# One change to a two-block transformer kernel on one Trainium2 core: the order of the query tiles in the causal attention

## The chip, the cores and the metric

One core of a Trainium2 chip, with its engines: TensorE (PE), VectorE (DVE), ScalarE (ACT), GpSimd (POOL) and SyncE (SP), which issues the DMAs. The metric is the time of one launch on the device, in microseconds. Before the change it is 3773.17 us, the median of 3 runs.

## The reference

Two blocks, each with two layers, one after the other on a sequence of 512 tokens with 1024 features, all in float32. The first block has full attention, a gated spatial unit and a squared-ReLU MLP; nothing of it is changed. In each layer of the second block a mixer stands between two SwiGLU MLPs. It joins a pooling part with 12 heads of causal attention: 6 heads with 96 features a query and key (MLA), and 6 with 64 features and a forget gate whose cumulated logarithm is added to the logits (FOX). Cut to the attention:

```python
def one_block(args):                      # for i in range(4): 128 queries
    sc = einsum('bhqd,bhkd->bhqk', q_blk, k) * scale
    if log_decay_cum is not None:
        sc = sc + c_blk[..., :, None] - log_decay_cum[..., None, :]
    qpos = i * 128 + arange(128)
    sc = where(kpos[None, :] <= qpos[:, None], sc, -inf)
    p = softmax(sc, axis=-1)
    return einsum('bhqk,bhkd->bhqd', p, v)
out = lax.map(one_block, (arange(4), qb))
```

Query block i sees keys 0 to 128 (i + 1), so the four blocks of a head have 128, 256, 384 and 512 keys. They don't depend on each other.

## The kernel before, in words

The program is a list of stages, and every engine walks through the same list with its own instructions; semaphores alone tie them together. Nearly all of the time goes into linear stages, which stream weights from HBM, split each into a high and a low part (ScalarE L1211, VectorE L1529) and multiply three times (L748 to L750), so that the product is exact enough in float32.

The stage "attention" (`st.kind == "attention"`) occurs in two forms. With `st.first` it is the first block's; the change leaves that as it is. Without it, it is the causal attention of the second block, once in each of two layers: 12 heads by 4 query tiles, 48 units. `unit(st, u)` (L468) gives head `u // 4` and turn `u % 4`, and the turn is the query tile; `n_keys` (L458) gives its keys.

A unit u passes through these steps, each engine working in order of u:

- TensorE, `scores(u)` (L1106): three matmuls L1136 to L1138 (low by high, high by low, high by high) with the tile's queries as weights and all its keys moving, and L1139, which adds the mask to the last 128 keys. The result goes to one of four PSUM banks.
- VectorE L1971: the negated row maximum. ScalarE L1491: exp of the scores with that bias, and the sum of each row. VectorE L1977: the reciprocal of the sum, issued one unit later. GpSimd L2053: the probabilities are multiplied by it.
- TensorE, `turn_p` (L1155): a transpose for each 128 keys, three units behind the scores. ScalarE L1481 copies the result out of PSUM, in the same unit.
- TensorE, `values` (L1176): one float32 matmul for each 128 keys, five units behind the scores, which the trace records as two matmuls each.

So TensorE's order is scores(u), turn_p(u - 3), values(u - 5), and so on. ScalarE's is the copy of unit u - 3, the exponential of u, and behind a head's last tile, six units later, the copy-out L1266 of the finished head; of an odd head also the high part of the pair's result (L1270, which the trace shows as L1236), and VectorE subtracts the low part (L1964, shown as L1585). VectorE's order is maximum of u, reciprocal of u - 1, and the splits.

The splits: the scores of a head need its queries and keys as high and low parts. `prepares` (L496) places this at turn 1 of the head before: there ScalarE makes two high parts (L1250, shown as L1236) behind its exponential, and VectorE subtracts to get two low parts (L1594, shown as L1585) behind its maximum and reciprocal. The next head's first scores wait for them (L1125). For heads 6 and 7 there is one more of each, and GpSimd zeroes rows first. GpSimd does this, and the selector rows of heads 6 to 11 (L2060 to L2063), behind the last tile of a head. In the second head both engines also split two tiles of the pooling part (L1496, L1985).

Of the kernel before, what the change touches and what calls it, by code (L numbers as in the profile page):

```python
# [21 lines left out]
P = 128  # L22
# [79 lines left out]
def build_program(nc, a, out):  # L102
    from contextlib import ExitStack
    ctx = ExitStack()
    with ctx:
# [349 lines left out]
        ff_t = {"lat": [z[:, 2048:2560], z[:, 2560:3072]], "ctx": [z[:, 3072:3328], z[:, 3328:3584]]}  # L455
        ff_r = {"lat": [z[:, 3584:4096], z[:, 4096:4608]], "ctx": [z[:, 4608:4864], z[:, 4864:5120]]}

        def n_keys(st, qt):  # L458
            if st.first:
                return C + T if st.s == "lat" else C  # L460
            return (qt + 1) * P

        def key_groups(st, qt):

# [95 lines left out]
        with nc.Block() as block:  # L560
# [179 lines left out]
            def _(pe):  # L740
# [85 lines left out]
                for st in stages:  # L826
# [259 lines left out]
                    elif st.kind == "attention":  # L1086
                        if st.first:
                            pe.wait_ge(S["q_fin"], st.at("q_fin", 0))
                            pe.wait_ge(S["q_n"], st.at("q_n", 0))
                            pe.wait_ge(S["v_copied"], st.at("v_copied", 0))  # L1090
                        else:
                            pe.wait_ge(S["r_const"], 4)
                            pe.wait_ge(S["z_taken"], st.at("z_taken", 0))
                            pe.wait_ge(S["mla_qf"], st.at("mla_qf", 0))
                            pe.wait_ge(S["mla_qc"], st.at("mla_qc", 0))
                            pe.wait_ge(S["mla_kc"], st.at("mla_kc", 0))
                            pe.wait_ge(S["mla_vc"], st.at("mla_vc", 0))
                            pe.wait_ge(S["fox_vc"], st.at("fox_vc", 0))
                            pe.wait_ge(S["pool_t"], st.at("pool_t", 0))

                        if st.at("ao_copied", 0):
                            pe.wait_ge(S["ao_copied"], st.at("ao_copied", 0))
                        U = st.heads * st.nq
                        groups = all_groups(st)

                        def scores(u):  # L1106
                            hd, qt = unit(st, u)
                            n = n_keys(st, qt)
                            if u >= s_depth(st):

                                pe.wait_ge(S["p_exp"], st.at("p_exp", u + 1 - s_depth(st)))
                            dst = s_slot(st, u, n)
                            if st.first:
                                if qt == 0:

                                    pe.wait_ge(S["q_los"], st.at("q_los", hd))
                                    pe.wait_ge(S["k_los"], st.qk.at("k_los", 2 + 2 * (hd // 4)))
                                q = q_hl[:, hd % 2, qt * P:(qt + 1) * P]
                                for c0 in range(0, n, BANK):
                                    c1 = min(n, c0 + BANK)  # L1120
                                    nc.tensor.matmul(dst[:, c0:c1], q, k_hi[:, hd // 4, c0:c1], start=True, stop=False)
                                    mm = nc.tensor.matmul(dst[:, c0:c1], q, k_lo[hd // 4][:, c0:c1], start=False, stop=True)
                            else:
                                if qt == 0:
                                    pe.wait_ge(S["q_los"], st.at("q_los", 2 * hd))  # L1125
                                    if hd >= MLA_H:

                                        f = hd - MLA_H
                                        pe.wait_ge(S["sel_done"], st.at("sel_done", f + 1))
                                        if f < 2:  # L1130
                                            pe.wait_ge(S["c_rows"], st.at("c_rows", f + 1))
                                            pe.wait_ge(S["c_lo"], st.at("c_lo", f + 1))
                                r1 = MLA_D if hd < MLA_H else P
                                qh, ql, kh, kl = split2(hd)
                                t0, t1 = qt * P, (qt + 1) * P
                                nc.tensor.matmul(dst, ql[0:r1, t0:t1], kh[0:r1, 0:n], start=True, stop=False)  # L1136
                                nc.tensor.matmul(dst, qh[0:r1, t0:t1], kl[0:r1, 0:n], start=False, stop=False)
                                nc.tensor.matmul(dst, qh[0:r1, t0:t1], kh[0:r1, 0:n], start=False, stop=False)  # L1138
                                mm = nc.tensor.matmul(dst[:, n - P:n], ident_r[:], mask_r[:], start=False, stop=True)  # L1139
                            mm.then_inc(S["s_ready"], 1)  # L1140

                        def turn_p(v):

                            pe.wait_ge(S["p_norm"], st.at("p_norm", v + 1))
                            p = att_p(st, v, n_keys(st, unit(st, v)[1]))
                            for i, (w, kts) in enumerate(groups):
                                if w != v:
                                    continue
                                if i >= 2:

                                    act = on_act(st, i - 2)
                                    n = "pt_act" if act else "pt_dve"
                                    pe.wait_ge(S[n], st.at(n, copies(st, i - 1, act)))
                                for j, kt in enumerate(kts):
                                    mm = nc.tensor.transpose(bank(4 + i % 2)[:, j * P:(j + 1) * P], p[:, kt * P:(kt + 1) * P],  # L1155
                                                             ident)
                                mm.then_inc(S["p_turned"], 1)

                        def values(v):
                            hd, qt = unit(st, v)  # L1160
                            done = sum(w <= v for w, _ in groups)
                            for act in (True, False):
                                n = "pt_act" if act else "pt_dve"
                                if copies(st, done, act):
                                    pe.wait_ge(S[n], st.at(n, copies(st, done, act)))
                            if qt == 0 and hd >= 2:
                                pe.wait_ge(S["ao_copied"], st.at("ao_copied", hd - 1))
                            nk = n_keys(st, qt) // P
                            for kt in range(nk):
                                if st.first:  # L1170
                                    val = v_all[:, kt, :]
                                elif hd < MLA_H:
                                    val = v_mla[:, kt, P * (hd // 2):P * (hd // 2) + P]
                                else:
                                    val = zt(11 + (hd - MLA_H) // 2)[:, kt * P:(kt + 1) * P]
                                mm = nc.tensor.matmul(bank(6 + hd % 2)[:, qt * P:(qt + 1) * P], val,  # L1176
                                                      att_pt(st, v, kt * P, (kt + 1) * P), start=(kt == 0), stop=(kt == nk - 1))
                            mm.then_inc(S["pv_done"], 1)
                        for u in range(U + lag(st) + 2):
                            if u < U:  # L1180
                                scores(u)
                            if 0 <= u - lag(st) < U:
                                turn_p(u - lag(st))
                            if u - lag(st) - 2 >= 0:
                                values(u - lag(st) - 2)
                    elif st.kind == "store":
                        for t in range(TT):
                            for half in range(2):
                                i = 2 * t + half
                                if i == 0:  # L1190
                                    pe.wait_ge(S["y_ready"], KD)
                                if i >= 4:
                                    pe.wait_ge(S["y_copied"], i - 3)
                                for j in range(4):
                                    mm = nc.tensor.transpose(bank(i % 4)[:, j * P:(j + 1) * P],
                                                             x_lat[:, 4 * half + j, t * P:(t + 1) * P], ident)
                                mm.then_inc(S["y_turned"], 1)
# [910 lines left out]
```

## Time and profile before

| | before |
|---|---|
| median of 3 runs | 3773.17 us (3770.12 to 3774.13) |
| the profiled execution | 3771.62 us |
| its span, first to last instruction | 3769.8 us |
| mean granted TensorE clock | 0.965 |
| TensorE matmul busy | 3518.4 us (93%) |
| VectorE busy | 1872.9 us (50%) |
| ScalarE busy | 1195.4 us (32%) |
| GpSimd busy | 384.8 us (10%) |

The profile is one execution of the program on the chip. Busy times are sums over instructions; matmuls overlap in the pipeline and their ends are modelled, so two rows in sequence can overlap, and the start of the next row is the better mark of what one costs. A row of the timeline has the start in us from the span's start, the time in us, the engine, the line of the kernel with the operation, output and inputs with partitions and elements, and how many instructions are merged; in brackets the idle time of the engine before it and what ended it. A granted clock of 1.00 is 2.4 GHz, one of 0.50 is 1.2 GHz. The causal attention stages lie at about 2263 to 2357 us and 3243 to 3338 us.

### The profile page before, as it was taken

Reading aid. Unit: us, or ns where it says so; the run is one execution under the profiler, and the core shown is the slowest. Engines: PE = TensorE matmul, PEld = TensorE weight load, DVE = VectorE, ACT = ScalarE, POOL = GpSimd, SP = SyncE. Lnnn points to the kernel's source line nnn. Section 1 sums busy time; section 2 is a strip of 40 time slices with the busy share of each in tenths; the row PEclk is TensorE's granted clock in tenths of the full one; section 3 lists DMA queues with packets and bytes.
Section 4 is the critical chain, followed back from the end, with each engine's and each line's share of the span. In section 5 each row is a group of like instructions: output and inputs, shape, how many; then the busy total and the mean of one; then the engine's idle time right before and its main releaser. Section 6 shows DMA issues by size and latency. Waiting matters only on the chain.

```text
span 3769.8 us, 47435 instructions
## 1 busy us (share of the span) xinstructions
PE 3518.4 (93%) x17196; PEld 2907.5 (77%) x17196; DVE 1872.9 (50%) x2732; ACT 1195.4 (32%) x1873; POOL 384.8 (10%) x430
## 2 busy tenths in 40 slices
PE   7947999999988699999999998999999999899998
PEld 4826878888867487888888867788888887778886
DVE  5565575544442744335434564543454355554343
ACT  2115321212222443223323237322332223543232
POOL 1002320000020120001000213100010012230001
PEclk8968999999998799999999999999999999999998
DMA  5300123333312012333333420233333333113332
GB/s 185 118 23 17 36 88 122 112 123 123 100 54 75 1 34 78 96 100 95 95 95 97 109 64 10 84 100 92 103 89 100 91 104 85 29 45 95 100 97 76
DMA packets 551249, 314.71 MB, mean 83 GB/s; under 512 B 31102, under 2 KB 524888, under 8 KB 551128
## 3 DMA queue, kind: packets, MB, share of 16 engines
q1 hardware_dynamic: 551128, 313.12, 27.9%
q8 instruction: 73, 1.20, 0.1%
q14 instruction: 48, 0.39, 0.0%
HBM read 310.98 MB, written 2.10 MB: 83 GB/s over the span
## 4 chain that ended last, share of the span: by engine, by line
PE 83%; DVE 9%; ACT 3%; issue 2%; POOL 1%; DMA 0%; SPq 0%; ACTq 0%; DVEq 0%; POOLq 0%
PE ps L748 25%; PE ps L749 25%; PE ps L750 25%; PE ps L1176 2%; PE ps L1155 1%; DVE nmax L1971 1%; DVE scr L1928 1%; ACT scr L1491 1%; PE ps L809 1%; POOL scr L2053 1%; PE ps L852 1%; DVE scr L1677 1%; DVE hl_lat L1669 1%; ACT w_hi_sb L1211 1%; DVE hl_ctx L1585 0%
## 5 line engine op out<-in xcount | busy, mean ns | idle before, releaser
L1529 DVE TENSOR_TENSOR w_lo_sb<-w_raw,w_hi_sb 128x1024 fp32r<-128x1024 f32 (+1 forms) x460 | 588.3, 1279 | 1343.5 <-ACT w_hi_sb L1211 1342.1
L1211 ACT ACTIVATE w_hi_sb<-w_raw 128x1024 fp32r<-128x1024 f32 (+1 forms) x460 | 506.1, 1101 | 1455.8 <-PE ps L750 1405.9
L748 PE MATMUL ps<-hh_lat,w_lo_sb 128*128 128x512 f32 x1936 | 772.9, 399 | 39.4 <-DVE hl_lat L1669 22.4
L749 PE MATMUL ps<-hl_lat,w_hi_sb 128*128 128x512 f32 x1936 | 758.4, 392 | 0.0
L750 PE MATMUL ps<-hh_lat,w_hi_sb 128*128 128x512 f32 x1936 | 757.5, 391 | 0.0
L748 PEld LDWEIGHTS ps<-hh_lat,w_lo_sb 128*128 128x128 f32 x1936 | 366.0, 189 | 135.9 <-issue 28.7
L749 PEld LDWEIGHTS ps<-hl_lat,w_hi_sb 128*128 128x128 f32 x1936 | 366.8, 189 | 76.8 <-issue 4.5
L750 PEld LDWEIGHTS ps<-hh_lat,w_hi_sb 128*128 128x128 f32 x1936 | 366.1, 189 | 77.6
L748 PE MATMUL ps<-h2h,w_lo_sb 128*128 128x512 f32 x704 | 275.2, 391 | 1.9 <-DVE z L1860 1.5
L749 PE MATMUL ps<-h2l,w_hi_sb 128*128 128x512 f32 x704 | 273.9, 389 | 0.0
L750 PE MATMUL ps<-h2h,w_hi_sb 128*128 128x512 f32 x704 | 273.9, 389 | 0.0
L749 PE MATMUL ps<-m2l,w_hi_sb 128*128 128x512 f32 x704 | 273.9, 389 | 0.0
L748 PE MATMUL ps<-m2h,w_lo_sb 128*128 128x512 f32 x704 | 273.9, 389 | 0.0
L750 PE MATMUL ps<-m2h,w_hi_sb 128*128 128x512 f32 x704 | 273.9, 389 | 0.0
L748 PE MATMUL ps<-m1h_lat,w_lo_sb 128*128 128x512 f32 x512 | 202.2, 395 | 2.7 <-DVE x_ctx L1805 2.7
L749 PE MATMUL ps<-m1l_lat,w_hi_sb 128*128 128x512 f32 x512 | 201.0, 393 | 0.0
L750 PE MATMUL ps<-m1h_lat,w_hi_sb 128*128 128x512 f32 x512 | 200.7, 392 | 0.0
L2016 POOL TENSOR_TENSOR x_ctx<-x_lat 128x512 f32<-128x512 f32 x7 | 7.3, 1040 | 1584.8 <-DVE x_lat L1805 1584.8
L2053 POOL TENSOR_SCALAR scr<-scr,rinv 128x768 f32<-128x768 f32 (+2 forms) x128 | 86.1, 673 | 808.0 <-DVE rinv L1977 807.1
L748 PEld LDWEIGHTS ps<-h2h,w_lo_sb 128*128 128x128 f32 x704 | 132.2, 188 | 31.5 <-DVE z L1860 2.3
L750 PEld LDWEIGHTS ps<-m2h,w_hi_sb 128*128 128x128 f32 x704 | 132.2, 188 | 27.6
L750 PEld LDWEIGHTS ps<-h2h,w_hi_sb 128*128 128x128 f32 x704 | 132.2, 188 | 27.6
(280 smaller groups left out, 5410.1 us busy)
## 6 DMA issues: line engine op xcount, KB each, us to landing
w_raw<-in_ffn_w_gu SPq DMA_DIRECT2D x176, 512.0 KB, 3.8
w_raw<-in_w_ff SPq DMA_DIRECT2D x128, 512.0 KB, 4.0
w_raw<-in_ffn_w_down SPq DMA_DIRECT2D x64, 704.0 KB, 4.6
z<-in_w_mod SPq DMA_DIRECT2D x64, 512.0 KB, 5.0
w_raw<-in_w_in SPq DMA_DIRECT2D x56, 512.0 KB, 3.8
w_raw<-in_w_out SPq DMA_DIRECT2D x32, 512.0 KB, 4.0
scr<-in_w_mod SPq DMA_DIRECT2D x16, 512.0 KB, 5.0
scr<-in_w_mod SPq DMA_DIRECT2D x3, 2048.0 KB, 12.2
```

Of the source, the lines that this page charges most:

```text
L748: nc.tensor.matmul(dst, wl, hi[:, k, 0:n], start=(k == 0), stop=False)
L749: nc.tensor.matmul(dst, wh, lo[:, k, 0:n], start=False, stop=False)
L750: mm = nc.tensor.matmul(dst, wh, hi[:, k, 0:n], start=False, stop=(k == kt - 1))
L809: mm = nc.tensor.matmul(bank(b)[:, 2 * m + c:2 * m + c + 1], feed_acc(n, c)[:, m * P:(m + 1) * P], one_col[:], start=True, stop=True)
L852: mm = nc.tensor.matmul(bank(5 + n % 3)[0:2, :], silu_c[:, :, k], mod_slot(n % 3)[:, k, :], start=(k == 0), stop=(k == KD - 1))
L1155: mm = nc.tensor.transpose(bank(4 + i % 2)[:, j * P:(j + 1) * P], p[:, kt * P:(kt + 1) * P], ident)
L1176: mm = nc.tensor.matmul(bank(6 + hd % 2)[:, qt * P:(qt + 1) * P], val, att_pt(st, v, kt * P, (kt + 1) * P), start=(kt == 0), stop=(kt == n ...
L1211: nc.scalar.activation(w_hi_sb[:, slot, 0:width], w_raw[:, slot, 0:width], ACT.Copy).then_inc(S["w_hi"], 1)
L1491: nc.scalar.activation(att_p(st, u, n), s_slot(st, u, n), ACT.Exp, bias=nmax[:, i:i + 1], accum_out=rsum[:, i:i + 1]).then_inc(S["p_exp"], 1)
L1529: nc.vector.tensor_tensor(w_lo_sb[:, slot, 0:width], w_raw[:, slot, 0:width], w_hi_sb[:, slot, 0:width].bitcast(F32), ALU.subtract).then_i ...
L1669: nc.vector.scalar_tensor_tensor(HL[s][:, m, :], norm_tmp[i % 2][:, 0:W[s]], st.b_col(s, m), HH[s][:, m, :].bitcast(F32), ALU.add, ALU.sub ...
L2053: nc.gpsimd.tensor_scalar(pr, pr, rinv[:, i:i + 1], 0.0, ALU.mult, ALU.add).then_inc(S["p_norm"], 1)
```

## The change

A new function maps the turn of a unit to its query tile, in the causal attention only: turn 0 is tile 0, turn 1 is tile 3, turn 2 is tile 1, turn 3 is tile 2. The number of keys, the query columns of the scores and the output columns of the values go by the tile. What is bound to a turn (`prepares`, the copy-out behind the last turn, the waits of turn 0) stays with the turn. Every instruction is still there; sizes and addresses change places.

```diff
+        def q_tile(st, turn):
+
+            return turn if st.first else (0, 3, 1, 2)[turn]
+
         def n_keys(st, qt):
             if st.first:
                 return C + T if st.s == "lat" else C
-            return (qt + 1) * P
+            return (q_tile(st, qt) + 1) * P
...
                                 qh, ql, kh, kl = split2(hd)
-                                t0, t1 = qt * P, (qt + 1) * P
+                                t0, t1 = q_tile(st, qt) * P, (q_tile(st, qt) + 1) * P
                                 nc.tensor.matmul(dst, ql[0:r1, t0:t1], kh[0:r1, 0:n], start=True, stop=False)
...
-                            nk = n_keys(st, qt) // P
+                            nk, t0 = n_keys(st, qt) // P, q_tile(st, qt) * P
                             for kt in range(nk):
...
-                                mm = nc.tensor.matmul(bank(6 + hd % 2)[:, qt * P:(qt + 1) * P], val,
+                                mm = nc.tensor.matmul(bank(6 + hd % 2)[:, t0:t0 + P], val,
                                                       att_pt(st, v, kt * P, (kt + 1) * P), start=(kt == 0), stop=(kt == nk - 1))
```

## Rows read from the trace of the kernel before

**Rows 1.** The page's chain that ended last, shares of the span by engine.

```profile
PE 83%; DVE 9%; ACT 3%; issue 2%; POOL 1%; DMA 0%; SPq 0%; ACTq 0%; DVEq 0%; POOLq 0%
```

**Rows 2.** Timeline of VectorE, both causal stages: first and last 384-key maximum of 12.

```profile
2267.45 0.55 DVE L1971 TENSOR_REDUCE nmax<-ps 128x1 f32<-128x384 f32 x1
...
2349.33 0.55 DVE L1971 TENSOR_REDUCE nmax<-ps 128x1 f32<-128x384 f32 x1
...
3247.74 0.55 DVE L1971 TENSOR_REDUCE nmax<-ps 128x1 f32<-128x384 f32 x1
...
3330.34 0.55 DVE L1971 TENSOR_REDUCE nmax<-ps 128x1 f32<-128x384 f32 x1
```

**Rows 3.** Timeline of all engines, one head of the first stage, 2288.5 to 2295.1.

```profile
2288.51 0.55 DVE L1971 TENSOR_REDUCE nmax<-ps 128x1 f32<-128x384 f32 x1
...
2289.22 0.48 POOL L2053 TENSOR_SCALAR scr<-scr,rinv 128x256 f32<-128x256 f32 x1 [4.68 <-DVE rinv L1977]
...
2289.76 0.44 PE L1155 MATMUL ps<-konst,scr 128*128 128x128 f32 x2 [0.99 <-POOL scr L2053]
...
2290.03 1.06 PE L1176 MATMUL ps<-scr,z 128*128 128x128 f32 x8
...
2290.84 0.36 PE L1136 MATMUL ps<-hh_ctx 96*128 96x256 f32 x1
...
2291.55 0.42 DVE L1971 TENSOR_REDUCE nmax<-ps 128x1 f32<-128x256 f32 x1 [0.75 <-PE ps L1139]
...
2292.27 0.47 ACT L1491 ACTIVATE scr<-ps,nmax 128x256 f32<-128x256 f32 x1
...
2292.72 0.58 ACT L1266 ACTIVATE scr<-ps 64x512 f32<-64x512 f32 x1
...
2293.86 1.29 DVE L1585 TENSOR_TENSOR hl_ctx<-scr,hl_ctx 96x512 fp32r<-96x512 f32 x2 [1.81 <-ACT hl_ctx L1236]
...
2295.07 0.55 DVE L1971 TENSOR_REDUCE nmax<-ps 128x1 f32<-128x384 f32 x1
```

**Rows 4.** The same timeline: what the 512-key tile costs in that head.

```profile
2289.05 0.67 DVE L1971 TENSOR_REDUCE nmax<-ps 128x1 f32<-128x512 f32 x1
...
2289.82 0.69 ACT L1491 ACTIVATE z<-ps,nmax 128x512 f32<-128x512 f32 x1
...
2293.30 0.48 PE L1136 MATMUL ps<-hh_ctx 96*128 96x512 f32 x1
...
2294.08 0.23 PE L1139 MATMUL ps<-mask_r,ident_r 128*128 128x128 f32 x1
```

**Rows 5.** Timeline, last head of the first stage: normalising, transposes and values of 512 keys.

```profile
2351.71 0.69 POOL L2053 TENSOR_SCALAR z<-z,rinv 128x512 f32<-128x512 f32 x1 [0.25 <-DVE rinv L1977]
...
2352.46 0.66 PE L1155 MATMUL ps<-konst,z 128*128 128x128 f32 x4
...
2352.95 2.17 PE L1176 MATMUL ps<-scr,z 128*128 128x128 f32 x18
```

**Rows 6.** Timeline of the first two heads of the first stage, at half clock.

```profile
2263.57 0.52 PE L1136 MATMUL ps<-hh_ctx 96*128 96x256 f32 x1
...
2264.43 0.63 PE L1136 MATMUL ps<-hh_ctx 96*128 96x384 f32 x1
...
2265.60 0.73 PE L1136 MATMUL ps<-hh_ctx 96*128 96x512 f32 x1
...
2267.09 0.41 PE L1155 MATMUL ps<-konst,scr 128*128 128x128 f32 x1
...
2270.16 0.42 DVE L1971 TENSOR_REDUCE nmax<-ps 128x1 f32<-128x256 f32 x1 [0.43 <-PE ps L1139]
...
2271.21 0.47 ACT L1491 ACTIVATE scr<-ps,nmax 128x256 f32<-128x256 f32 x1
```

**Rows 7.** Windows of 4 us: busy time and instructions by engine, granted clock, DMA.

```profile
2304.00:2308.00 4.00, 2.89 (x19) 2.89 (x20) 2.08 (x8) 2.14 (x9) 2.78 (x6) 0.78 0.00 0
2336.00:2340.00 4.00, 3.75 (x20) 3.75 (x21) 1.22 (x6) 2.20 (x10) 2.45 (x5) 0.62 0.00 0
```

## The prediction

> **What bounds the kernel now.** I read first the page's chain by engine: TensorE holds 83% of it [rows 1], nearly all of that the large matmuls of the linear stages, which the change does not touch. So only the two causal attention stages can move the time. There I read the timeline of all engines and looked at which wait ends last. In each stage VectorE takes the row maximum of a head's 384-key tile right after it has split the next head's operands (L1585, two at a time). The starts of that maximum are therefore a clock for the heads: 12 of them from 2267.45 to 2349.33 us, which is 81.88 us for 11 heads or 7.44 us each, and 12 from 3247.74 to 3330.34, 7.51 us each [rows 2]. Together this is about 165 us, so a microsecond a head is 22 us, 0.6%.
>
> One head is a closed loop, and [rows 3] show it whole; I give times after the maximum's start at 2288.51. Maximum 384 ends at 0.55; the reciprocal behind it frees GpSimd, which normalises the previous tile (256 keys) at 0.71; TensorE, which had been idle for 0.99, transposes it at 1.25; it does eight value matmuls at 1.52 and the 256-key scores at 2.33; VectorE, idle for 0.75, takes their maximum at 3.04; ScalarE starts the exponential at 3.76, the copy-out of an earlier head at 4.21 and then the high parts of the next head; VectorE, idle for 1.81, subtracts at 5.35 and reaches the next 384-key maximum at 6.56. Every engine idles somewhere, so what bounds a head is latency round this loop and no engine's busy time. Odd and even heads differ only behind the exponential, where a finished pair of heads is split too, and that part does not depend on the tile's size.
>
> **What the change does to the loop.** The sizes become 128, 512, 256, 384 keys. The splits for the next head stay at turn 1 of the loop of units. That turn was the 256-key tile and is now the 512-key tile. So the tile whose scores, maximum and exponential stand between two splits becomes the largest. All matmuls, transposes, copies and DMAs keep their number; none is added. No DMA is issued inside these stages for the moved work, and SP's and POOL's instructions keep their places by turn: POOL's zeroing and selector copies stand behind the last tile of a head, which shrinks from 512 to 384 keys, so they come no later relative to the loop. I price them at nothing, covered by POOL's wait for a reciprocal (4.68 in the head of [rows 3]); if that cover went, the next head's first scores would wait.
>
> Term by term, at the full clock:
> - First maximum after the splits: 256 instead of 384 keys, 0.42 for 0.55, **-0.13** [rows 3].
> - Normalising: 512 instead of 256 keys. From GpSimd's start to the first transpose it is 0.54 for 256 [rows 3] and 0.75 for 512 [rows 5], **+0.21**.
> - Transposes: four instead of two. After a stall, two take 0.27 until the value matmuls begin [rows 3], four take 0.49 [rows 5], **+0.22**.
> - Values that stand in between: the previous head's last tile has 384 instead of 512 keys, six matmuls instead of eight. Eight take 0.81, about 0.10 each [rows 3], so **-0.20**.
> - Scores: from the first matmul to the maximum's start 0.71 for 256 [rows 3]. For 512 from 2293.30 to 2294.08 + 0.23, 1.01 [rows 4], **+0.30**.
> - Maximum and exponential: from one start to the other 0.72 for 256 [rows 3]. This was set by the copy of the transposed 384-key tile on ScalarE, not by the 0.42 of the maximum. For 512 the maximum takes 0.67 [rows 4] and then sets it by itself, with the 0.04 that ScalarE needs, 0.71: **0**. The copy there is smaller (256 keys) and ends about 0.15 earlier by my reckoning. If it didn't, 0.1 is added.
> - Exponential: 0.69 instead of 0.47 before ScalarE's next instruction [rows 4, 3], **+0.22**.
>
> The sum is +0.62; walking the times through gives the exponential at 1.33 + 0.49 + 0.61 + 1.01 + 0.71 = 4.15 after the 256-key maximum, and the copy-out at 4.80 to 4.82 instead of 4.21, **+0.6 a head**. Everything behind it shifts with it: VectorE's wait for the high parts takes all of it. Behind the 512-key scores, which end at 3.43, TensorE still has 14 value matmuls and 6 transposes at 0.10 and the scores of 256 and 384 keys, under 0.71 and under 1.01: free by 6.5 to 7.1. The splits end at about 7.2, so TensorE is still not the bound, if barely.
>
> Now over a stage. Nine heads pay 0.6: 5.4. In the first two the clock is half. There 512-key scores occupy TensorE for 1.49 against 0.86 for 256 [rows 6], +0.63. The first loop start moves by 0.63 + 0.25 (maximum) + 0.22 = +1.1. The first loop proper has no value matmuls in it: normalising and transposes add about 0.09 + 0.43 (TensorE came late there before, and 0.22 doubles), the scores 0.63, the exponential 0.22; the copy on ScalarE had held the exponential until 1.05 after its maximum began [rows 6], which falls to 0.71, -0.34: +1.0. The second head carries two more splits on VectorE (the pooled columns), which hide part of it; between 0 and 0.6, I take 0.15, the low end, since those splits stand ahead of the very same maximum. Two later heads in each stage run at half clock already; there the transposes, values and scores cost 0.3 more: +0.6. At the end of the stage the last head's last tile is 384 keys. Its transposes no longer wait for a 512-key normalising (0.69, just before 2352.46 [rows 5]), so the 18 matmuls of the tail start about 3.16 after the last loop start (six values, two transposes, two values and three transposes in one run behind 1.82) instead of 3.62 (2352.95 less 2349.33 [rows 5, 2]): -0.5. A stage: 1.1 + 1.0 + 0.15 + 5.4 + 0.6 - 0.5 = 7.75; two stages **+15.5 us**.
>
> **The clock.** Behind the slow start the granted clock drops in two places of each stage, four in all, to 0.62 to 0.78 of a 4 us window (two stand in [rows 7]), that is for a part of each at 1.2 GHz and not 2.4, after heads with long TensorE waits. With the same matmuls in a loop 8% longer, waits grow. A head at half clock pays, on the TensorE part of the loop (0.49 + 0.61 + 1.01 = 2.1 at full clock), between 1 and 2 us. None more and ten more falls bound it; no row settles it. I take two more falls, since the four of now come in a fifth of the 22 heads and the stalls grow by only 0.6 us in 7.4: **+3**. The Trainium skill, "TensorE: Matmul & The Clock Gate", section on HAM oscillation, warns that waits between bursts of matmuls put the clock back to half so that the next burst starts slow. By it alone, with each stalled head starting slow, the sum would be some 24 us more. The trace agrees only in part: most heads of now stall and yet run at the full clock.
>
> The profiled execution took 3771.62 us (span 3769.8). 3771.6 + 15.5 + 3 = 3790; the median of the runs shown stands 1.55 above that execution, so I say 3791. A difference within 0.2%, 7.5 us, is about what a measurement here cannot tell from none.
>
> **Rivals.**
> - Faster. Two of the terms are gains, the earlier release by the smaller maximum and the six value matmuls, with the shorter tail. If TensorE's queue let the slot-1 scores run ahead of the transposes (or these tiles were covered by another engine), only the gains would be left: (-0.13 - 0.20) x 18 - 0.5 x 2 = -7, so 3766. It decides in the 0.75 us that VectorE idles before the maximum of the split's tile: if that wait belonged to something else than those scores, this is what happens. Against it, the releaser of the wait is the score matmul itself, and the scores start straight behind the value matmuls [rows 3]. 5%.
> - No difference. Half of the terms are hidden, for example because the wait of TensorE before the transposes (0.99) absorbs the 512-key normalising; +0.2 a head would leave 3778. Against it, this wait ends with the normalising and not before it. 7%.
> - Slower still. The clock falls in half of the heads that are now fast: eight more falls of 1.5 us, +12, 3800 to 3803. For it, the long stalls of odd heads get longer; against it, the head of [rows 3] stalled for 0.99 and kept the clock. 13%.
> - It doesn't do what it says: the tile order could be cancelled if the turn and not the tile carried the sizes everywhere. It does not, since the number of keys is taken through the new order on every engine. Under 1%.
>
> **Numbers.** The forecast has 75%: 3784 to 3797 by itself (no further fall and 0.5 a head; four further falls). For 8 in 10 with the neighbours I take 3780 to 3802. Faster by over 0.2% 0.05; within 0.2% (up to 3780.7) 0.08; slower 0.87.
>
> **What would show it.** Right: the two attention stages take 90 and 91 us instead of 82 and 83 between the first and last of the maxima behind the splits; from such a maximum to the first exponential of 512 keys about 4.15; TensorE's transposes behind the splits start 0.08 later and four at a time; VectorE's wait for the high parts grows by over half a microsecond a head; the tail of each stage shrinks; everything outside keeps its length. Wrong: if the wait for the high parts does not grow, or ScalarE, not the score matmuls and their maximum, holds the exponential; or if more than eight heads a stage show a granted clock of half.

## The result, and the profile after

The changed kernel takes 3791.75 us, the median of 5 runs (3791.25 to 3796.73); the kernel before takes 3773.17 beside it (5 runs, 3769.11 to 3774.13). The ratio is 1.0056, with a 95% interval of 1.0041 to 1.0071: the change made the kernel slower, by 18.6 us.

The page of the changed kernel, its first line and the chain by engine; it answers to [rows 1]:

```profile
span 3789.9 us, 47435 instructions
...
PE 83%; DVE 9%; ACT 3%; issue 2%; POOL 2%; DMA 1%; SPq 0%; DVEq 0%; POOLq 0%; ACTq 0%
```

The page shows nothing: the same number of instructions (47435), the same shares of the chain within a point. So I measured the two causal stages by themselves, from their first score matmul to the first matmul of the next stage. Before they are 94.8 and 95.5 us, after it 107.1 and 104.1, together 21.0 more. Everything else is 3579.5 us of the span before and 3578.6 after. The time is all in these stages.

(Lines of the code stand four lower in the changed kernel: L1136 is L1140, L1139 is L1143, L1155 is L1159, L1176 is L1180, L1491 is L1495, L1585 is L1589, L1971 is L1975, L2053 is L2057, L1266 is L1270.)

The timeline of VectorE, first and last maximum behind the splits in each stage, now of 256 keys; it answers to [rows 2]:

```profile
2265.96 0.41 DVE L1975 TENSOR_REDUCE nmax<-ps 128x1 f32<-128x256 f32 x1
...
2359.43 0.42 DVE L1975 TENSOR_REDUCE nmax<-ps 128x1 f32<-128x256 f32 x1
...
3260.09 0.41 DVE L1975 TENSOR_REDUCE nmax<-ps 128x1 f32<-128x256 f32 x1
...
3350.55 0.42 DVE L1975 TENSOR_REDUCE nmax<-ps 128x1 f32<-128x256 f32 x1
```

The 11 heads between them take 93.5 and 90.5 us where [rows 2] have 81.9 and 82.6. One head of the second stage at the full clock, timeline of all engines; it answers to [rows 3, 4]:

```profile
3283.03 0.41 DVE L1975 TENSOR_REDUCE nmax<-ps 128x1 f32<-128x256 f32 x1
...
3283.60 0.69 POOL L2057 TENSOR_SCALAR scr<-scr,rinv 128x512 f32<-128x512 f32 x1 [4.49 <-DVE rinv L1981]
...
3284.35 0.66 PE L1159 MATMUL ps<-konst,scr 128*128 128x128 f32 x4 [1.07 <-POOL scr L2057]
...
3284.84 0.83 PE L1180 MATMUL ps<-scr,z 128*128 128x128 f32 x6
...
3285.43 0.47 PE L1140 MATMUL ps<-hh_ctx 96*128 96x512 f32 x1
...
3286.47 0.69 DVE L1975 TENSOR_REDUCE nmax<-ps 128x1 f32<-128x512 f32 x1 [1.51 <-PE ps L1143]
...
3287.20 0.69 ACT L1495 ACTIVATE scr<-ps,nmax 128x512 f32<-128x512 f32 x1
...
3287.88 0.58 ACT L1270 ACTIVATE scr<-ps 64x512 f32<-64x512 f32 x1
...
3289.01 1.29 DVE L1589 TENSOR_TENSOR hl_ctx<-scr,hl_ctx 96x512 fp32r<-96x512 f32 x2 [1.77 <-ACT hl_ctx L1240]
...
3290.22 0.41 DVE L1975 TENSOR_REDUCE nmax<-ps 128x1 f32<-128x256 f32 x1
```

Read it as the same loop, in us after its first row, with the head of [rows 3, 4] beside it: transposes at 1.32 (1.25), values 1.81 (1.52), scores 2.40 (2.33), maximum 3.44 (3.04), exponential 4.17 (3.76), copy-out 4.85 (4.21), next loop 7.19 (6.56). The head is 0.63 longer. VectorE now waits 1.51 for the score matmuls instead of 0.75. TensorE's wait before the transposes did not shrink to absorb the longer normalising: it is 1.07, beside 0.99 before.

Here is a head that did not run at the full clock, and in the last line the first scores of the head above, which did; then windows of 4 us (busy time and count by engine, granted clock, DMA), which answer to [rows 7]:

```profile
2288.62 0.30 PE L1140 MATMUL ps<-hh_ctx 96*128 96x128 f32 x1 [1.57 <-DVE hh_ctx L1589]
...
2290.33 1.11 PE L1159 MATMUL ps<-konst,scr 128*128 128x128 f32 x4 [1.07 <-POOL scr L2057]
...
2292.38 0.77 PE L1140 MATMUL ps<-hh_ctx 96*128 96x512 f32 x1
...
2294.15 0.69 DVE L1975 TENSOR_REDUCE nmax<-ps 128x1 f32<-128x512 f32 x1 [3.20 <-PE ps L1143]
...
3282.65 0.30 PE L1140 MATMUL ps<-hh_ctx 96*128 96x128 f32 x1 [1.55 <-DVE hh_ctx L1589]
```

```profile
2288.00:2292.00 4.00, 2.30 (x12) 2.19 (x13) 2.46 (x8) 2.01 (x8) 1.76 (x3) 0.69 0.00 0
2292.00:2296.00 4.00, 4.00 (x19) 3.71 (x18) 0.76 (x2) 1.85 (x7) 0.38 (x1) 0.50 0.00 0
...
2308.00:2312.00 4.00, 3.35 (x13) 3.16 (x14) 0.78 (x4) 2.01 (x8) 3.67 (x7) 0.50 0.00 0
```

From the transposes to the 512-key maximum it is 3.82 here and 2.12 in the head above. The clock fell to 1.2 GHz behind two waits of TensorE, 1.57 and 1.07, with little work between them. But the head above is the same head of the other stage, with the same two waits, 1.55 and 1.07, and its clock stayed at 2.4 GHz. What decides between the two is not shown. Counted in windows, the granted clock falls eight times inside the two stages (five and three) where it fell four times before. Each fall makes a head longer, by 0.7 to 1.7 us (beside the same head of e7 below, where the clock is held up).

### The profile page after: what moved, and what is told of

Its sections match the earlier page's. It is cut to its first block, busy times and chain, and to the rows that moved or that the text cites. A ratio compares the mean times of both kernels' runs of the same rounds, so it can differ in the third digit from the quotient of the medians.

```text
span 3789.9 us, 47435 instructions
## 1 busy us (share of the span) xinstructions
PE 3529.9 (93%) x17196; PEld 2915.1 (77%) x17196; DVE 1873.4 (49%) x2732; ACT 1199.8 (32%) x1873; POOL 385.6 (10%) x430
## 4 chain that ended last, share of the span: by engine, by line
PE 83%; DVE 9%; ACT 3%; issue 2%; POOL 2%; DMA 1%; SPq 0%; DVEq 0%; POOLq 0%; ACTq 0%
PE ps L752 25%; PE ps L753 25%; PE ps L754 25%; PE ps L1180 2%; PE ps L1159 1%; DVE nmax L1975 1%; DVE scr L1932 1%; POOL scr L2057 1%; ACT scr L1495 1%; PE ps L813 1%; PE ps L856 1%; DVE scr L1681 1%; DVE hl_lat L1673 1%; ACT w_hi_sb L1215 1%; ACT scr L1270 0%
## 5 line engine op out<-in xcount | busy, mean ns | idle before, releaser
L2057 POOL TENSOR_SCALAR scr<-scr,rinv 128x768 f32<-128x768 f32 (+3 forms) x128 | 91.7, 716 | 834.5 <-DVE rinv L1981 834.4
L1975 DVE TENSOR_REDUCE nmax<-ps 128x1 f32<-128x768 f32 (+4 forms) x176 | 113.7, 647 | 93.6 <-PE ps L1143 46.9
L753 PEld LDWEIGHTS ps<-h2l,w_hi_sb 128*128 128x128 f32 x704 | 132.2, 188 | 27.8 <-issue 0.5
```

The costliest lines, as they stand in the source:

```text
L753: nc.tensor.matmul(dst, wh, lo[:, k, 0:n], start=False, stop=False)
L1975: nc.vector.tensor_reduce(nmax[:, i:i + 1], s_slot(st, u, n), AX.X, ALU.max, negate=True).then_inc(S["s_max"], 1)
L2057: nc.gpsimd.tensor_scalar(pr, pr, rinv[:, i:i + 1], 0.0, ALU.mult, ALU.add).then_inc(S["p_norm"], 1)
```

## The experiments

Eleven kernels ran. Times are medians, each beside the kernel before on the same chip (3770.3 to 3772.0); "stages" is the sum of the two causal stages, read as above from the one execution of each kernel that was traced; "head" is from one split to the next at the full clock, for the two kinds of head without (a) and with (b) the split of a finished pair.

| kernel | time | ratio to before | stages | head a, b |
|---|---|---|---|---|
| before | 3773.2 | | 190.3 | 7.36, 7.17 |
| the change | 3791.8 | 1.0041 to 1.0071 | 211.3 | 8.00, 7.80 |
| e1, 128 keys at the split | 3761.5 | 0.9958 to 0.9982 | 181.5 | 7.03, 6.82 |
| e2, 384 keys at the split | 3782.5 | 1.0014 to 1.0032 | 203.8 | 7.60, - |
| e3, 256 at the split, 384 last | 3776.5 | 1.0004 to 1.0023 | 197.2 | 7.49, - |
| e4, change, split at turn 2 | 3807.9 | 1.0076 to 1.0107 | 225.9 | - |
| e5, before, split at turn 0 | 3759.8 | 0.9960 to 0.9982 | 178.6 | 5.73, 7.40 |
| e6, change, split at turn 0 | 3770.4 | 0.9989 to 1.0008 | 189.7 | 6.10, 8.13 |
| e7, change, TensorE kept busy | 3783.2 | 1.0022 to 1.0049 | 203.0 | 8.00, 7.80 |
| e8, change, one score matmul | 3775.8 | 1.0006 to 1.0025 | 193.5 | 7.54, 7.33 |
| e9, change, 128 columns normalised | 3783.2 | 1.0017 to 1.0036 | 205.6 | 7.68, - |
| e10, before, TensorE kept busy | 3767.9 | 0.9981 to 0.9999 | 186.8 | 7.36, 7.16 |
| e11, e5 with TensorE kept busy | 3755.2 | 0.9941 to 0.9968 | 178.4 | 5.79, 7.39 |

A dash: every such head had a fall of the clock in it, or (e4) the loop is another one.

**e1 to e3: which tile stands at the split.** Only the tuple of the order changes:

```diff
-            return turn if st.first else (0, 3, 1, 2)[turn]
+            return turn if st.first else (1, 0, 2, 3)[turn]    # e1
+            return turn if st.first else (0, 2, 1, 3)[turn]    # e2
+            return turn if st.first else (0, 1, 3, 2)[turn]    # e3
```

> Tile order second, first, third, last (256, 128, 384, 512 keys): the tile whose turn carries the split of the next head has 128 keys instead of 256 before and 512 after. Theory A (a head is a latency loop through the scores, maximum and exponential of the split's tile): against the kernel before each head is shorter by normalising 0.11, one transpose 0.10, scores 0.08 and exponential 0.10, so about 0.4 us; 10 heads a stage, two stages: -8 us, and fewer stalls spare up to two falls of the clock, so 3761 to 3766 where the kernel before has 3773. Theory B (the added time of the change is the clock's alone, the loop is bounded elsewhere): within 3 us of the kernel before. Theory C (it is the 512-key tile's place close behind the first that costs): as before, 3773, since 512 is last here.

> Tile order first, third, second, last (128, 384, 256, 512 keys): 384 keys at the split. Theory A: against before -0.13 (maximum of 256 behind the split), +0.11 (normalising), +0.06 to 0.11 (third transpose), +0.16 (scores), +0.11 (exponential), about +0.35 us a head at full clock, 22 heads: +7, and one or two more falls of the clock: +7 to +11, 3780 to 3784. Theory B: 0, or the price of further falls alone, with heads at full clock as long as before. Theory C: within 3 us of before.

> Tile order first, second, last, third (128, 256, 512, 384 keys): the split's tile is 256 keys as before, but the last tile is 384 as after the change. Theory A: maximum behind the split +0.13, values six for eight -0.20, so about -0.07 us a head, and -0.4 at each stage's tail: -1 to -4, 3769 to 3772. If any move of the 512-key tile off the last place cost the time: towards 3790.

With 128, 256, 384 and 512 keys at the split the head takes 7.03, 7.36, 7.60 and 8.00 and the kernel 3761.5, 3773.2, 3782.5 and 3791.8. The size of that tile orders the kernels, and e1, with a 512-key tile that is still last, is faster than the kernel before. Theories B and C fall as the whole cause; e6 below shows that moving the split away does not make the place of the 512-key tile free. e2's time is in its range, but its head grew by 0.24 and not by about 0.35.

e3 missed: +0.13 us a head where I had said -0.07. Its timeline, around the 256-key exponential at the full clock:

```profile
2279.39 0.62 PE L1159 MATMUL ps<-konst,z 128*128 128x128 f32 x4
2279.59 0.42 DVE L1975 TENSOR_REDUCE nmax<-ps 128x1 f32<-128x256 f32 x1 [0.53 <-PE ps L1143]
2280.04 0.60 ACT L1485 ACTIVATE scr<-ps 128x512 f32<-128x512 f32 x1 [0.55 <-PE ps L1159]
2280.53 0.47 ACT L1495 ACTIVATE scr<-ps,nmax 128x256 f32<-128x256 f32 x1
```

The maximum was done at 2280.01, but on ScalarE the exponential stands behind the copy of the transposed tile of turn 2. With 512 keys that tile takes one transpose and 0.11 of copy more, so from maximum to exponential it is 0.94 and not 0.72 as in [rows 3]: +0.22, with the -0.07 of the other terms +0.15. The prediction had named that copy; the expectation of e3 forgot it. So two sizes count: that of turn 1, and, through the copy, that of turn 2.

**e8 and e9: two of the terms alone.** e8 leaves out the two correction matmuls of the 512-key scores; e9 leaves keys 128 to 511 of that tile unnormalised.

```diff
-                                nc.tensor.matmul(dst, ql[0:r1, t0:t1], kh[0:r1, 0:n], start=True, stop=False)
-                                nc.tensor.matmul(dst, qh[0:r1, t0:t1], kl[0:r1, 0:n], start=False, stop=False)
-                                nc.tensor.matmul(dst, qh[0:r1, t0:t1], kh[0:r1, 0:n], start=False, stop=False)
+                                if qt != 1:
+                                    nc.tensor.matmul(dst, ql[0:r1, t0:t1], kh[0:r1, 0:n], start=True, stop=False)
+                                    nc.tensor.matmul(dst, qh[0:r1, t0:t1], kl[0:r1, 0:n], start=False, stop=False)
+                                nc.tensor.matmul(dst, qh[0:r1, t0:t1], kh[0:r1, 0:n], start=qt == 1, stop=False)   # e8
...
                             pool.wait_ge(S["p_inv"], st.at("p_inv", v + 1))
+                            if not st.first and v % 4 == 1:
+                                pr = pr[:, 0:P]                                                                     # e9
```

> The changed kernel, with the scores of the 512-key tile done by one matmul (high by high) instead of three; the two correction matmuls of that tile are left out. Theory A (the scores of the split's tile lie on the loop at their full length): minus 2 x 0.23 at full clock, twice that at half: -0.46 to -0.9 us in each of 22 heads, -10 to -15: 3777 to 3782. Rival (ScalarE's or VectorE's order bounds, TensorE has slack there): within 3 us of 3791.

> The changed kernel, with GpSimd normalising only the first 128 columns of the tile at turn 1 (in the causal and only there; keys 128 to 511 of that tile stay unnormalised). Theory A (normalising stands on the loop): 0.69 becomes 0.37, -0.32 us a head, 22 heads, -7, and one or two falls fewer: 3780 to 3785; at full clock 7.7 us a head instead of 8.0 and 7.5 instead of 7.8. Rival (TensorE waits for something else before those transposes): within 3 us of 3791.

e8's head is 0.46 shorter, two matmuls of 0.23. e9's is 0.32 shorter, 0.69 less 0.37 or 0.38 for 128 columns; two splits in a row in its timeline are 7.67 apart:

```profile
2279.84 1.29 DVE L1589 TENSOR_TENSOR hl_ctx<-scr,hl_ctx 96x512 fp32r<-96x512 f32 x2 [1.78 <-ACT hl_ctx L1240]
...
2287.51 1.29 DVE L1589 TENSOR_TENSOR hh_ctx<-scr,hh_ctx 96x512 fp32r<-96x512 f32 x2 [2.57 <-ACT hh_ctx L1240]
```

Both stages of the loop, TensorE's scores and GpSimd's normalising, give back within a hundredth or two, in a head at the full clock, what is taken from them. GpSimd is busy for 10% of the kernel and its 0.3 us still count in full. e8 fell one us below its range: its stages are 17.8 shorter, where 22 heads of 0.46 would be 10, and its trace has six falls of the clock for eight. e9's stages are 5.7 shorter, where 22 heads of 0.32 would be 7; one or two falls fewer were expected, and its trace still has eight.

**e7, e10: the clock.** Matmuls without a use fill TensorE's waits around a head's first scores. They read constants and weights already split, and write score banks which the next real matmul starts anew.

```diff
+                        def keep_busy(hd, dst, k):
+                            pe.wait_ge(S["w_hi"], st.chunk0 + 1)
+                            for _ in range(k):
+                                nc.tensor.matmul(dst, ident_r[:], w_hi_sb[:, 0, 0:BANK], start=True, stop=True)
...
+                                    if hd >= 1:
+                                        keep_busy(hd, s_slot(st, u, BANK), 2 if hd % 2 else 6)
                                     pe.wait_ge(S["q_los"], st.at("q_los", 2 * hd))
...
+                            if not st.first and u < U and u % 4 == 0 and u >= 4:
+                                pe.wait_ge(S["p_exp"], st.at("p_exp", u - 2))
+                                keep_busy(u // 4, s_slot(st, u + 1, BANK), 1 if u // 4 % 2 else 3)
                             if 0 <= u - lag(st) < U:
                                 turn_p(u - lag(st))
```

(e10 has 4 and 1 ahead of the scores instead of 6 and 2.)

> The changed kernel with idle stretches of TensorE filled: ahead of a head's first scores 6 matmuls of 512 columns (even heads) or 2 (odd), behind them 3 or 1, into score banks whose next real matmul starts them anew; about 0.21 us each at full clock, inside waits of 1.57, 1.07 and 0.37 us. Clock part of theory A: eight falls of the clock inside the two stages are worth about 8 us of the change's 21 (8.5 us over the full-clock heads, by head): with them gone 3783 to 3787; heads at full clock as long as in the changed kernel or up to 0.2 us longer. Rival (falls cost nothing, since other engines' latency is the bound): 3790 or more.

> The kernel before, with TensorE's waits around a head's first scores filled (4 or 1 matmuls of 512 columns ahead of them, 3 or 1 behind). By head, the clock's falls cost the kernel before about 3 us beyond heads at full clock, so 3767 to 3771, heads at full clock as before (7.36 and 7.17). If TensorE had no such room: slower than 3773.

The windows of e7 from about the place where the changed kernel fell to half:

```profile
2284.00:2288.00 4.00, 3.75 (x21) 2.65 (x19) 2.83 (x8) 2.72 (x8) 0.55 (x1) 1.00 0.00 0
2288.00:2292.00 4.00, 3.80 (x31) 3.67 (x32) 1.20 (x5) 2.89 (x10) 1.59 (x4) 1.00 0.00 0
...
2308.00:2312.00 4.00, 2.84 (x23) 2.43 (x22) 2.30 (x4) 3.10 (x7) 0.58 (x2) 1.00 0.00 0
```

Behind the slow start no window of either stage is below 1.00 in e7, and its full-clock heads are 8.00 and 7.80, exactly those of the change. Its stages are 8.3 us shorter. Between the medians it is 8.6, but they were taken on different chips; each beside its own kernel before, the change costs 18.6 us and e7 12.9. The mean granted clock agrees in every run: 0.965 to 0.969 in e7 for 0.960 to 0.962 in the change. A like filling takes 3.5 us from the stages of the kernel before (e10), with the same heads of 7.36 and 7.16. So with the clock held up on both sides the change costs 203.0 - 186.8 = 16.2 us, and without, 21.0: about 16 for the loop and 5 for the clock. The filling itself costs a little at the slow start, 1.6 us in e7 and 1.0 in e10. With that taken out, head by head, the loop is worth 15.6 and the clock 5.4.

**e4 to e6, e11: where the split stands.** `prepares` is edited to `qt == 2` on the change (e4), and to `qt == 0` on the kernel before (e5) and on the change (e6).

```diff
-            return hd + 1 if qt == 1 and hd + 1 < st.heads else None
+            return hd + 1 if qt == 0 and hd + 1 < st.heads else None
```

> The changed kernel's order, with the split of the next head at turn 2 (256 keys) instead of turn 1 (512 keys). Theory A: the loop then closes through the 256-key scores and exponential, normalising no longer stands in it, nor does the copy-out of the earlier head (it stays at turn 1); by rows of before 0.15 + 0.6 (scores of 128) + 0.44 (four transposes) + 0.6 (six values) + 0.84 (scores of 512) + 0.22 + 0.14 + 0.71 (scores of 256) + 0.72 (maximum) + 0.45 (exponential) + 0.6 (high part) + 1.3 (splits) = 6.8 us a head, odd and even, where before has 7.4 and the change about 8.3: 3755 to 3768, faster than both. Theory B or C (the place of 512 itself or the clock costs the time): stays above 3780.

> The kernel before (tiles first to last), with the split of the next head at turn 0 (128 keys) instead of turn 1. Theory A, with what e4 taught (the copy-out of an earlier head and its high part stand ahead of every later exponential on ScalarE): the split now stands behind the shortest exponential and ahead of the copy-out, and the next head's scores have three units of lead; 6.3 to 7.0 us a head instead of 7.4: 3755 to 3768. If what matters is only the size of the tile at turn 1, whatever stands there: as before, 3773.

> The changed kernel's order (first, last, second, third) with the split at turn 0 (128 keys). Theory A: the 512-key tile no longer stands between two splits; most of the change's 18 us goes away: 3758 to 3775. Rival (the 512-key tile right behind the first costs by itself, through the four transposes and the bank it holds): stays at 3785 or more.

e4 was my largest miss: 3807.9 where I had said 3755 to 3768. One loop of it in the timeline:

```profile
2293.11 0.30 PE L1140 MATMUL ps<-hh_ctx 96*128 96x128 f32 x1 [3.21 <-DVE hh_ctx L1589]
...
2295.55 0.77 PE L1140 MATMUL ps<-hh_ctx 96*128 96x512 f32 x1
...
2297.28 0.69 DVE L1975 TENSOR_REDUCE nmax<-ps 128x1 f32<-128x512 f32 x1 [2.95 <-PE ps L1143]
...
2298.00 0.69 ACT L1495 ACTIVATE scr<-ps,nmax 128x512 f32<-128x512 f32 x1
...
2298.68 0.58 ACT L1270 ACTIVATE scr<-ps 64x512 f32<-64x512 f32 x1
...
2299.53 0.46 ACT L1495 ACTIVATE z<-ps,nmax 128x256 f32<-128x256 f32 x1
...
2300.64 1.29 DVE L1589 TENSOR_TENSOR hl_ctx<-scr,hl_ctx 96x512 fp32r<-96x512 f32 x2 [1.66 <-ACT hl_ctx L1240]
```

I had put the 256-key exponential 0.72 behind its maximum. But ScalarE goes in order, so the 512-key exponential, the copy-out and a copy stand before it: the 512-key tile left the split's turn and stayed in the loop. The split also came one unit later and left TensorE idle for 3.21 at a time, and the clock fell behind that (0.70 of the window from 2292 to 2296, 1.00 before it). So "the tile at the split" is short for all that stands, on every engine, between two splits.

With the split at turn 0 there is a unit more of lead, and the copy-out is behind it. e5 takes 3759.8 beside 3770.3 of the kernel before, 10.5 us less. e6 takes 3770.4, within 0.2% of the kernel before and inside its range, but it is still 10.6 slower than e5 on the same chip. The right comparison for the order is the one with e5. The new place of the split takes 11.7 us of stage from the first order by itself; at this place the new order costs 11.1 us of stage, and at turn 1 it cost 21.0. So about half of its cost stays, in falls of the clock (six for e5's three) and in heads of 6.10 and 8.13 against 5.73 and 7.40. The rival of e6's expectation, that the 512-key tile behind the first costs by itself, is wrong in its number and partly right in kind. The two timelines show where; first e5, then e6:

```profile
3250.29 1.29 DVE L1585 TENSOR_TENSOR hl_ctx<-scr,hl_ctx 96x512 fp32r<-96x512 f32 x2 [0.98 <-ACT hl_ctx L1236]
...
3251.50 0.41 DVE L1971 TENSOR_REDUCE nmax<-ps 128x1 f32<-128x256 f32 x1
...
3251.95 0.47 ACT L1491 ACTIVATE scr<-ps,nmax 128x256 f32<-128x256 f32 x1 [0.80 <-DVE nmax L1971]
...
3252.42 0.58 ACT L1266 ACTIVATE scr<-ps 64x512 f32<-64x512 f32 x1
```

```profile
3255.99 1.29 DVE L1589 TENSOR_TENSOR hl_ctx<-scr,hl_ctx 96x512 fp32r<-96x512 f32 x2 [0.97 <-ACT hl_ctx L1240]
...
3257.20 0.68 DVE L1975 TENSOR_REDUCE nmax<-ps 128x1 f32<-128x512 f32 x1
...
3257.92 0.69 ACT L1495 ACTIVATE scr<-ps,nmax 128x512 f32<-128x512 f32 x1 [1.17 <-DVE nmax L1975]
...
3258.60 0.57 ACT L1270 ACTIVATE scr<-ps 64x512 f32<-64x512 f32 x1
```

The tile of turn 1 is now the first that VectorE and ScalarE take up behind the split. With 512 keys its maximum and its exponential are longer, and the copy-out starts 2.61 behind the split instead of 2.13, +0.48, of which 0.11 comes back before the next split. In the other heads it is 0.48 there too (2.73 for 2.25) and 0.25 more behind it. The 512-key tile has left the split's turn, and again it has not left the loop.

e11 adds 6 matmuls of filling (1 in odd heads) behind the first scores to e5.

> The kernel before with the split at turn 0, and TensorE's wait behind the first scores (1.78 us in even heads) filled by 6 matmuls of 512 columns, 1 in odd heads. Theory A: three falls of the clock go, 0.7 to 1.5 us each: 3755 to 3759, the fastest of all. If the filling delays the transposes: 3760 or more.

At 3755.2 it is the fastest kernel here, 0.9955 of before (0.9941 to 0.9968). Its clock does not fall behind the start, as expected. But its stages are as long as e5's, 178.4 and 178.6: the filling cost at the slow start (the second head takes 5.72 instead of 5.20) what it gave later. The 4.6 us between their medians lie outside the stages, where the traces differ by 6 us without a reason in the code. That e11 beats both kernels is shown; that it beats e5 is not.

## Why the prediction was right

The forecast was 3791, for 3791.75 measured, and its steps can be checked one by one.

- **The bound.** A head is a latency loop, and no engine's busy time limits it: e8 and e9 change one engine each and the head follows by 0.46 and 0.32.
- **The marks.** Between the first and last maxima behind the splits the prediction had 90 and 91 us. The second stage takes 90.5; the first takes 93.5, with five falls of the clock for the second's three. One step was wrong: VectorE's wait for the high parts was to take all of the 0.6, and not growing was named as a sign of being wrong. It did not grow (1.77 in the head shown, 1.81 in [rows 3]). What grew is the wait for the score matmuls, 1.51 for 0.75. VectorE's maximum then ends 0.67 later in the loop (at 4.13 for 3.46) and the high parts come 0.64 later, so the wait between them stays; the length of the loop is as forecast. ScalarE holding the exponential, the other such sign, did not come.
- **The terms at full clock**, +0.62 forecast, +0.63 measured. The walk had transposes, scores, maximum and exponential at 1.33, 2.43, 3.44 and 4.15; they stand at 1.32, 2.40, 3.44 and 4.17. ScalarE's copy ended in time; the exponential waited for the maximum, as said. GpSimd's zeroing, priced at nothing, cost nothing: between e10 and e7 each of the nine later heads grew by 0.62 to 0.65.
- **The first heads.** The first loop start comes 5.89 after the first scores instead of 4.76, +1.13 for +1.1. The first loop is 7.13 instead of 6.08, +1.05 for +1.0. The second head pays 0.3 and 0.2 for 0.15.
- **The tail**, -0.5 forecast, -0.35 measured. From the last loop start to the next stage it is 7.78 instead of 8.13. The timeline of the last head answers to [rows 5]:

```profile
2360.01 0.69 POOL L2057 TENSOR_SCALAR scr<-scr,rinv 128x512 f32<-128x512 f32 x1 [2.77 <-DVE rinv L1981]
...
2360.76 0.65 PE L1159 MATMUL ps<-konst,scr 128*128 128x128 f32 x4 [0.65 <-POOL scr L2057]
...
2362.69 2.17 PE L1180 MATMUL ps<-scr,z 128*128 128x128 f32 x18
```

The 18 matmuls begin 3.26 after the loop's start, for 3.16 forecast and 3.62 before.

- **The sum of the loop terms**, 15.5 forecast. This holds 1.2 for heads at half clock behind the start, which e7 and e10 don't have, so 14.3 is to be set beside their 16.2 (15.6 without the filling's own cost). It is short by a little everywhere: nine heads 5.7 a stage for 5.4, the start 2.4 for 2.25, the tail -0.35 for -0.5.
- **The clock**, +3 forecast, or 4.2 with those 1.2; 4.8 measured, and 5.4 head by head. Here the step was mis-sized: two more falls were taken and four came. It lay between the bounds given. The rival of eight more falls did not come. The Trainium skill's page "TensorE: Matmul & The Clock Gate", section on HAM oscillation, has stalls between bursts put the clock back. The traces bear it out in kind, and e7 shows the cure. But the page's own case has one long wait for a DMA before every burst; here the waits shown are 1.57 us and shorter, some heads fell and others, such as the one at 3283.03 above, did not. So the 24 us that the prediction drew from it, with every stalled head slow, did not come.
- The median is 18.6 us above that of before, and the profiled spans differ by 20.1. The stages alone give 21.0, where 18.5 was forecast, and the rest of the span -0.9. The profiled execution of before was 1.55 below its median and that of the change was its median, which takes off another 1.5 of the difference. So the sum was 2.5 us short, and the hit to within 1 us is luck: spans outside the stages varied from 3574 to 3581 us over these kernels.

The rival on the other side needed VectorE's 0.75 of idle time to be someone else's wait. It doubled to 1.51, with the score matmul as its releaser, so it was not. The rival of hidden terms needed TensorE's wait to absorb the normalising, and e9 gives the whole 0.32 back. The one theory I had to mend is my own short form of it, in e3, e4 and e6: the sizes of the tiles around count through the order of the engines' queues.

## What to carry to other kernels

Where several engines work in order on a ring of small units, find the instruction that closes the ring (here the split of the next head) and walk one turn of it with times from the trace; what stands inside should be the smallest unit (128 keys there, in e1, is 10.5 us faster than the kernel before on the same chip), and an engine that is 90% idle, here GpSimd in e9, still pays in full there. When such a piece is moved, list everything that each in-order engine has queued ahead of it, or the walk is wrong by the largest item, as e4 was. The measure for it is the stage and the distance between two marks, not the launch: the distance of two marks repeated to 0.01 us, where launches of one kernel differ by several us.

## What I had not expected

- The clock fell behind single waits of TensorE of 1.57 and 1.07 us with 0.6 us of work between them, in some heads and not in others: the head at 3283.03, shown above, has the waits of 1.55 and 1.07 and ran at the full clock.
- Matmuls of no use made two kernels faster: by 8.3 us in the stages of the change and 3.5 in those of the kernel before. Its launch is 3.3 us faster (3767.9 beside 3771.2), with an interval that ends just short of no difference (0.9999). They cost nothing in full-clock heads; at the half-clock start they cost up to 0.5 us in a head.
- Moving one piece of preparation by one turn, an edit of one digit, is worth -11.7 us of stage in one direction (e5) and +14.6 in the other (e4, from the change), not far from the change under study.
